# Expert search of a routed layer: pruned pair search, index one-hots on ScalarE, twelve weight chunks loaded early, gathered-row products after both searches

## The chip, the cores and the metric

One core of one Trainium2 chip. The metric is the device time of one execution in microseconds (us), median of the runs. The engines named here are TensorE (PE), VectorE (DVE), ScalarE (ACT), GpSimd (POOL) and SyncE (SP), whose queue starts most transfers; GpSimd starts the indirect ones (gathers).

## The reference, cut to what matters

The program is a transformer stack on 256 tokens (two tiles of 128) of width 1024, in fp32: one block of attention, an expert layer, then two more mixers. The change lies in the expert layer alone:

```python
def chunk_fn(xc):                                   # xc: 128 tokens
    q = (xc @ w_query).reshape(C, 8, 2, 128)
    sc = einsum('thpd,hpnd->thpn', q, sub_keys)     # 8 heads, 2 halves, 128 keys
    top_s, top_i = lax.top_k(sc, 16)                # best 16 keys of each half
    cand_s = top_s[:, :, 0, :, None] + top_s[:, :, 1, None, :]   # 16 x 16 pairs
    cand_i = top_i[:, :, 0, :, None] * 128 + top_i[:, :, 1, None, :]
    best_s, best_pos = lax.top_k(cand_s, 16)        # best 16 pairs of each head
    experts = take_along_axis(cand_i, best_pos)     # 128 experts of 16384 for each token
    gates = softmax(best_s)
    act = gelu(einsum('cd,chkd->chk', xc, expert_down[experts]))
    return einsum('chk,chkd->cd', gates * act, expert_up[experts])
```

## The kernel before, in words

The two token tiles take `expert_down` by different routes. For the second tile (index 1) the whole matrix is multiplied: 128 dense chunks of 128 experts each, 512 KB a chunk, 16 matmul records on TensorE (`Chunks.project`, L1315); ScalarE applies the gelu to four chunks at a time (`Chunks.gelu`, L1319). For the first tile (index 0) GpSimd gathers the 128 chosen rows of every token, slot by slot, 512 KB a gather (L1417), and VectorE multiplies each gathered block by the token's row and sums it (`dots`, L1604). So 128 chunks and 128 gathers of equal size pass through the transfer engines. Chunks go through a ring of six buffers, gathers through `GATHERS` = 10 buffers; a chunk is loaded when the one six before it has been projected, a gather starts when the dot ten before it is done.

`select_phase` (L1324) runs through these stages; the order on each engine is written out by hand and semaphores join them.

- Stage A: query products and scores of 16 half-heads on TensorE (`queries`, `scores_of`); ScalarE and GpSimd split the weights, SP loads them ("route", 576 KB each, L1393). VectorE follows with the search of the first tile.
- Stage B: `BEFORE` = 48 chunks on TensorE (L1468). VectorE finishes the first tile's search (`halves`: best 16 keys of two half-heads, 128 values each; `pairs`: best 16 of 256 sums, two heads at a time; `indices`: from positions to expert numbers; `choose`: releases 64 gathers), then searches the second tile with 42 dots strewn between (`DOTS_...`, L1657 to L1670). Then both tiles' index columns are turned on TensorE (L1470).
- Stage C: 16 groups. A group is one `spread` on TensorE (gates are spread over the 16384 experts by products of two one-hots, `a_one` and `a_two`, both made by VectorE in `onehots`, L1618) and `BESIDE`/16 = 2 chunks. VectorE also merges a group (L1637) and makes two dots. ScalarE keeps each spread (L1521).
- Stage D: the next 40 chunks on TensorE (L1480); VectorE makes the remaining dots, with ten `join` products between.
- Stage E: once every dot is done (`dots_done`), the gelu of the dots, one more turn of columns (L1482), 16 spreads of the first tile and the last 8 chunks. Then the second matrix, `expert_up`, begins.

The gather buffers lie in the first tile's half of the big `table`, which nothing else uses until stage E.

Of the kernel before, what the change touches and what calls it, by code (L numbers as in the profile page):

```python
# [48 lines left out]
GATHERS = 10  # L49
# [4 lines left out]
DOTS_FIRST, DOTS_HALVES, DOTS_PAIRS, DOTS_INDEX, DOTS_TURN, DOTS_GROUP = 6, 2, 3, 4, 2, 2  # L54
# [22 lines left out]
def shape_constants():  # L77
# [22 lines left out]
    def by_token(v):  # L100
        return np.ascontiguousarray(v.reshape(NT, P, HD).transpose(1, 0, 2)).astype(f)
    return {
        "c_ident": np.eye(P, dtype=f),
# [1180 lines left out]
class Chunks:  # L1284
# [3 lines left out]
    def __init__(self, nc, ctx, u, down, h, raw):  # L1288
        self.u, self.down, self.h, self.raw = u, down, h, raw
        self.landed = [ctx.enter_context(nc.semaphore(f"down_landed{b}")) for b in range(RING)]  # L1290
        self.projected = ctx.enter_context(nc.semaphore("down_projected"))
        self.taken = ctx.enter_context(nc.semaphore("down_taken"))

    def buffer(self, n):
        return (n + FIRST_FREE) % RING

    def load(self, sp, n):

        b = self.buffer(n)
        sp.dma_start(self.raw[b][:, 0:KD, :], self.down[n]).then_inc(self.landed[b], 16)  # L1300

    def half(self, pe, n, h):

        b, g, i = self.buffer(n), n // 4, n % 4
        if h == 0:
            pe.wait_ge(self.landed[b], (n // RING + 1) * 16)
            if i == 0:
                wait(pe, self.taken, g - 1)
        for k in range(KD // 2 * h, KD // 2 * (h + 1)):
            mm = pe.matmul(self.u[g % 2][:, i * P:(i + 1) * P], self.raw[b][:, k, :], self.h[:, k, P:SEQ], start=k == 0,  # L1310
                           stop=k == KD - 1, skip_group_check=True)
        if h == 1:
            mm.then_inc(self.projected, 1)
# [10 lines left out]
def select_phase(nc, d, hT, hT_at, whole, sbt, raw, landed_q, table, table_at, h_row, chunks, up_in):  # L1324
# [19 lines left out]
    match, picked = [after_ring[:, 4 * D + n * D:4 * D + (n + 1) * D].rearrange("p (s k) -> p s k", k=TOPK) for n in range(2)]  # L1344
# [6 lines left out]
    gain_row = dense[:, 72 * P:80 * P]  # L1351
    cand, crest = [dense[:, (64 + 4 * n) * P:(68 + 4 * n) * P].rearrange("p (i a b) -> p i a b", i=2, a=TOPK) for n in range(2)]
    rest, eighth = [dense[:, (60 + 2 * n) * P:(62 + 2 * n) * P].rearrange("p (i c) -> p i c", i=2) for n in range(2)]
    pos = dense[:, 58 * P:60 * P].bitcast(U32).rearrange("p (t s) -> p t s", t=NT)
    number, partf = dense[:, 57 * P:58 * P], dense[:, 56 * P:56 * P + PART]
    digits = dense[:, 56 * P + PART:57 * P].bitcast(U32)
    qh = [dense[:, (80 + 2 * b) * P:(82 + 2 * b) * P] for b in range(2)]
    a_one, a_two = [[nc.alloc_sbuf_tensor_at(f"select_{n}{b}", [P, Q, P], F32, offset=hT_at + 4 * D * (2 * i + b))[:]
                     for b in range(2)] for i, n in enumerate(("a_one", "a_two"))]
    with ExitStack() as c:  # L1360
# [10 lines left out]
        expert = sb("expert", [P, SLOTS], U32)  # L1371
        u, act_u = sb("u", [P, SLOTS]), sb("act_u", [P, SLOTS])
# [6 lines left out]
        row_high, row_low, gain_in = sem("row_high"), sem("row_low"), sem("gain_in")  # L1379
        shifted_ready, gate_exp, cols_ready, cols_turned = [sem(n) for n in ("shifted", "gate_exp", "cols", "cols_turned")]  # L1380
        chosen, dotted, dots_done, u_ready = [sem(n) for n in ("chosen", "dotted", "dots_done", "u_ready")]
        gather_in = [sem(f"gather_in{b}") for b in range(GATHERS)]
        a_one_ready, a_two_ready, g_ready, g_kept, merged, freed = [sem(n) for n in ("a_one", "a_two", "g", "g_kept", "merged", "freed")]
# [3 lines left out]
        def _(sp):  # L1387
            for n in range(RING - FIRST_FREE):
                chunks.load(sp, n)
            sp.dma_start(gain_row, d["ffn_row"].broadcast_to([P, D])).then_inc(gain_in, 16)  # L1390
# [3 lines left out]
            for n in range(RING - FIRST_FREE, NKEYS):  # L1394
                if n < RING:
                    sp.wait_ge(s_ready, HP - NW + chunks.buffer(n) + 1)
                else:
                    sp.wait_ge(chunks.projected, n - RING + 1)
                chunks.load(sp, n)
            for n in range(UP_RING):  # L1400
                sp.wait_ge(chunks.projected, NKEYS - RING + n + 1)
# [3 lines left out]
        def _(pool):  # L1405
# [15 lines left out]
        def _(pe):  # L1421
# [31 lines left out]
            def spread(t, g):  # L1453
                m = t * GROUPS + g
                pe.wait_ge(a_one_ready, m + 1)
                pe.wait_ge(a_two_ready, m + 1)
                wait(pe, g_kept, m - 1)
                wait(pe, merged, min(m - 1, GROUPS))
                for q in range(Q):
                    mm = pe.matmul(gp[m % 2][:, q, :], a_two[m % 2][:, q, :], a_one[m % 2][:, q, :], start=True, stop=True)  # L1460
# [28 lines left out]
        def _(act):  # L1489
# [12 lines left out]

            second_row_high(act, hT, whole, row_high)
# [13 lines left out]
            late = BEFORE // 4  # L1517
            for g in range(GROUPS):
# [20 lines left out]
        def _(dve):  # L1539
# [20 lines left out]
            def pairs(t, h):  # L1560

                for i in range(2):
                    dve.tensor_tensor(cand[:, i], topv[:, t, (h + i) * 2, :].unsqueeze(2).broadcast_to([P, TOPK, TOPK]),
                                      topv[:, t, (h + i) * 2 + 1, :].unsqueeze(1).broadcast_to([P, TOPK, TOPK]), ALU.add)
                dve.drain()
                top16([(cand[:, i].rearrange("p a b -> p (a b)"), crest[:, i].rearrange("p a b -> p (a b)"),
                        lambda r, at=(h + i) * TOPK: bestv[:, t, at + 8 * r:at + 8 * r + 8],
                        lambda r, at=(h + i) * TOPK: pos[:, t, at + 8 * r:at + 8 * r + 8]) for i in range(2)])

            def indices(t, n):  # L1570

                at, heads = slice(n * PART, (n + 1) * PART), slice(n * HEADS_P, (n + 1) * HEADS_P)
                dve.tensor_copy(topi[:, t, heads, :], topu[:, t, heads, :])
                for half in (1, 0):
                    if half == 1:
                        dve.tensor_scalar(digits, pos[:, t, at], TOPK - 1, None, ALU.bitwise_and)
                    else:
                        dve.tensor_scalar(digits, pos[:, t, at], 4, None, ALU.logical_shift_right)
                    dve.drain()
                    dve.tensor_copy(partf, digits)  # L1580
                    dve.drain()
                    dve.tensor_tensor(match, partf.unsqueeze(2).broadcast_to([P, PART, TOPK]),
                                      sbt["iota"][:, 0:TOPK].unsqueeze(1).broadcast_to([P, PART, TOPK]), ALU.is_equal)
                    dve.drain()
                    own = topi[:, t, n * HEADS_P + half:(n + 1) * HEADS_P:2, :]
                    dve.tensor_tensor(picked.rearrange("p (h k) a -> p h k a", k=TOPK), match.rearrange("p (h k) a -> p h k a", k=TOPK),
                                      own.unsqueeze(2).broadcast_to([P, HEADS_P // 2, TOPK, TOPK]), ALU.mult)
                    dve.drain()
                    dve.tensor_reduce(index[half][:, t, at], picked, AX.X, ALU.add)
                    dve.drain()  # L1590
# [27 lines left out]
            def onehots(t, g):  # L1618
# [9 lines left out]
                dve.tensor_tensor(a_two[b], sbt["iota"][:].unsqueeze(1).broadcast_to([P, Q, P]),  # L1628
# [405 lines left out]
```

## Time and profile before

| what | us |
|---|---|
| median of 3 runs (1544.65 to 1545.93) | 1545.24 |
| the profiled execution | 1546.06 |
| its span, first to last instruction | 1544.3 |
| mean granted TensorE clock, share of full | 0.971 |
| PE busy, whole span | 1405.4 |
| DVE busy, whole span | 1038.5 |
| ACT busy, whole span | 557.5 |
| POOL busy, whole span | 212.1 |

The span shows TensorE busy for 91% of the time. That is a mean over phases: the page's slices show where it isn't. Each column is a fortieth of the span (38.6 us); PE and DMA are busy tenths.

```profile
PE   7998998880899874999999999999999999999998
DMA  7320159996899994256656556565544444226630
```

The expert search lies in the fifth to the seventeenth column. TensorE's 0 in the tenth column and the 7 and 4 around the fifteenth are the only large holes of the program, and the transfers are nearly full on both sides of the first of them.

### The profile page before, as it was taken

What the parts mean: (1) busy time and instruction counts of PE and PEld (TensorE: products, weight loads), DVE (VectorE), ACT (ScalarE), POOL (GpSimd) and SP (SyncE); (2) the same over time, 40 slices, a digit from 0 to 9 for tenths busy, and PEclk for the clock granted to TensorE, in tenths of its full rate; (3) what the DMA queues carried; (4) which work ended last, traced back from release to release, by engine and by line L of the source; (5) the groups of instructions that cost most, each with busy time, mean ns of one, the idle gap of its engine ahead of it and who ended that gap; (6) DMA issues with size and microseconds to landing.
All of it is one profiled execution on the core that took longest, in us unless ns stands there. A gap on an engine that the chain in (4) does not pass through costs nothing. (4 is left out here: it accounts for less than half of the span.)

```text
span 1544.3 us, 24562 instructions
## 1 busy us (share of the span) xinstructions
PE 1405.4 (91%) x8327; PEld 1203.9 (78%) x8327; DVE 1038.5 (67%) x2332; ACT 557.5 (36%) x1049; POOL 212.1 (14%) x170
## 2 busy tenths in 40 slices
PE   7998998880899874999999999999999999999998
PEld 4665698870899774877777777779999999759994
DVE  4666488999999557766666676665555555247762
ACT  2433251000121001333333333346666666326651
POOL 0000182544566530000000000000000000000000
PEclk9999999995899996999999999999999999999999
DMA  7320159996899994256656556565544444226630
GB/s 295 143 124 1 64 176 350 381 409 231 294 396 399 409 409 167 73 175 190 186 185 188 189 187 183 186 195 182 179 148 151 149 149 150 90 70 202 180 95 28
DMA packets 145238, 307.16 MB, mean 199 GB/s; under 512 B 39680, under 2 KB 89344, under 8 KB 143616
## 3 DMA queue, kind: packets, MB, share of 16 engines
q1 hardware_dynamic: 126720, 238.92, 46.3%
q0 software_dynamic: 18432, 67.12, 11.3%
q8 instruction: 50, 0.82, 0.2%
q14 instruction: 36, 0.29, 0.1%
HBM read 304.72 MB, written 1.29 MB: 198 GB/s over the span
## 5 line engine op out<-in xcount | busy, mean ns | idle before, releaser
L1310 PE MATMUL plain_u<-whole,ring 128*128 128x128 f32 x2048 | 250.7, 280 | 32.1 <-DMA ring<-in_downT 26.3
L1310 PEld LDWEIGHTS plain_u<-whole,ring 128*128 128x128 f32 x2048 | 238.0, 194 | 42.8 <-DMA ring<-in_downT 36.1
L1803 ACT ACTIVATE hT_high<-ring 128x1024 fp32r<-128x1024 f32 x128 | 135.7, 1061 | 224.9 <-PE experts_acc L237 223.8
L235 PE MATMUL experts_acc<-hT_high,experts_wh 128*128 128x512 f32 x512 | 204.3, 399 | 1.5 <-DVE hT_low L1819 1.5
L237 PE MATMUL experts_acc<-hT_high,experts_wl 128*128 128x512 f32 x512 | 203.4, 397 | 0.0
L236 PE MATMUL experts_acc<-hT_low,experts_wh 128*128 128x512 f32 x512 | 203.3, 397 | 0.0
L1417 POOL DMA_INDIRECT table<-in_down_rows,select_expert x128 | 168.9, 1320 | 174.8 <-DVE select_u L1604 143.9
L1604 DVE CUSTOM_DVE_ANT_0 table<-table,h_row 128x1024 f32<-128x1024 f32 x128 | 152.5, 1223 | 44.3 <-DMA table<-in_down_rows,select_expert 42.0
L1819 DVE TENSOR_TENSOR hT_low<-ring,hT_high 128x1024 fp32r<-128x1024 f32 x128 | 156.8, 1225 | 27.4 <-ACT hT_high L1803 27.4
L235 PE MATMUL mix_a_pj<-mix_a_wh,hT_high 128*128 128x384 f32 x368 | 129.1, 351 | 0.0
L235 PEld LDWEIGHTS experts_acc<-hT_high,experts_wh 128*128 128x128 f32 x512 | 96.7, 189 | 35.1 <-issue 7.6
L237 PE MATMUL mix_a_pj<-mix_a_wh,hT_low 128*128 128x384 f32 x368 | 123.5, 336 | 0.0
L236 PE MATMUL mix_a_pj<-mix_a_wl,hT_high 128*128 128x384 f32 x368 | 123.4, 335 | 0.0
L237 PEld LDWEIGHTS experts_acc<-hT_high,experts_wl 128*128 128x128 f32 x512 | 96.8, 189 | 23.3
L236 PEld LDWEIGHTS experts_acc<-hT_low,experts_wh 128*128 128x128 f32 x512 | 97.0, 189 | 17.8
L1321 ACT ACTIVATE table<-plain_u 128x512 f32<-128x512 f32 x30 | 17.9, 597 | 214.3 <-PE plain_u L1310 181.2
L665 PE MATMUL block_pj<-block_w_raw,whole 128*128 128x384 f32 x256 | 91.1, 487 | 1.0 <-PEq L1186 1.0
L614 DVE TENSOR_TENSOR mix_a_wl<-mix_raw,mix_a_wh 128x1536 fp32r<-128x1536 f32 x46 | 80.6, 1757 | 13.9 <-ACT mix_a_wh L845 12.1
L1815 DVE CAST experts_wh<-table 128x256 fp32r (+1 forms) x128 | 37.7, 295 | 75.3 <-PE experts_acc L237 75.0
L1460 PE MATMUL select_four<-select_a_one,select_a_two 128*128 128x128 f32 x512 | 66.2, 287 | 10.5 <-DVE select_a_two L1628 10.3
L1460 PEld LDWEIGHTS select_four<-select_a_one,select_a_two 128*128 128x128 f32 x512 | 63.4, 203 | 11.7 <-issue 11.7
L236 PEld LDWEIGHTS mix_a_pj<-mix_a_wl,hT_high 128*128 128x128 f32 x368 | 69.4, 188 | 0.0
(378 smaller groups left out, 2498.5 us busy)
## 6 DMA issues: line engine op xcount, KB each, us to landing
ring<-in_downT SPq DMA_DIRECT2D x128, 512.0 KB
ring<-in_up SPq DMA_DIRECT2D x128, 512.0 KB, 3.5
mix_raw<-in_wa SPq DMA_DIRECT2D x46, 768.0 KB, 6.1
block_w_raw<-in_w SPq DMA_DIRECT2D x16, 768.0 KB, 6.2
mix_raw<-in_wb SPq DMA_DIRECT2D x16, 768.0 KB, 6.8
ring<-in_route SPq DMA_DIRECT2D x16, 576.0 KB, 3.8
wo<-in_wo SPq DMA_DIRECT2D x4, 1024.0 KB, 8.1
mix_a_w_gate<-in_wa SPq DMA_DIRECT2D x8, 512.0 KB, 7.3
```

The costliest lines, as they stand in the source:

```text
L235: pe.matmul(out, lhs[0], rhs[0], start=start, stop=False, skip_group_check=True)
L236: pe.matmul(out, lhs[0], rhs[1], start=False, stop=False, skip_group_check=True)
L237: return pe.matmul(out, lhs[1], rhs[0], start=False, stop=stop, skip_group_check=True)
L614: eng.tensor_tensor(wl[w][:, k, c], pieces.raw[w][:, k, c], wh[w][:, k, c].bitcast(F32), ALU.subtract).then_inc(lows, 1)
L665: mm = pe.matmul(dst[:, 0:3 * P], hT[:, k, chunks[i][1] * P:(chunks[i][1] + 1) * P], pieces.raw[b][:, k, :], start=k == 0, stop=k == KD - ...
L1310: mm = pe.matmul(self.u[g % 2][:, i * P:(i + 1) * P], self.raw[b][:, k, :], self.h[:, k, P:SEQ], start=k == 0, stop=k == KD - 1, skip_grou ...
L1417: pool.indirect_dma_start(gathered[s % GATHERS], None, d["down_rows"], bass.IndirectOffsetOnAxis(ap=expert[:, s:s + 1], axis=0)).then_inc( ...
L1460: mm = pe.matmul(gp[m % 2][:, q, :], a_two[m % 2][:, q, :], a_one[m % 2][:, q, :], start=True, stop=True)
L1604: dve.tensor_tensor_reduce(gathered[b], gathered[b], h_row[:], 1.0, 0.0, ALU.mult, ALU.add, u[:, s:s + 1]).then_inc(dotted, 1)
L1803: act.activation(uh[b % 2], raw_u[b], ACT.Copy).then_inc(u_high, 1)
L1815: dve.tensor_copy(wh[b % 2][:], table[:, :, n, :])
L1819: dve.tensor_tensor(ul[b % 2], raw_u[b], uh[b % 2].bitcast(F32), ALU.subtract).then_inc(u_low, 1)
```

## The change

- `pairs`: of the 256 sums of two sorted lists only 64 can be among the best 16. Four rectangles of 16, 24, 16 and 8 sums replace the square, and four heads are done together. `indices` is rewritten: a position in the 64 is mapped to its first and second key with a table of row starts, differences of neighbouring keys and a word of bit masks (two small new constants are loaded).
- `GATHERS` is 12. The first 12 chunks are loaded into the 12 gather buffers in stage A, one behind each route load; the gather that takes over a buffer waits until its chunk has been projected. The ring then starts with chunk 12.
- The row for the dots is made first, in `h_row` itself. VectorE searches both tiles before the first dot: the `DOTS_` numbers ahead of stage C are 0, and 3 in each group of stage C.
- The one-hot `a_two` is made by ScalarE (`equal`: eight Squares of 128 columns and one Relu of 1024) in all groups of stage C and in 7 of 16 of stage E, with a third buffer (`whole`'s first half); VectorE keeps the other 9.

The core of the diff:

```diff
-GATHERS = 10
+GATHERS = 12
-DOTS_FIRST, DOTS_HALVES, DOTS_PAIRS, DOTS_INDEX, DOTS_TURN, DOTS_GROUP = 6, 2, 3, 4, 2, 2
+DOTS_FIRST, DOTS_HALVES, DOTS_INDEX, DOTS_TURN, DOTS_GROUP = 0, 0, 0, 0, 3
+RECTANGLES = ((0, 0, 1, 16), (16, 1, 4, 8), (40, 4, 8, 4), (56, 8, 16, 1))
+BY_SCALAR = (0, 1, 2, 5, 8, 11, 14)
...
     def load(self, sp, n):
+        if n < GATHERS:
+            sp.dma_start(self.early[n], self.down[n]).then_inc(self.landed_early[n], 16)
...
             for hp in range(NW, HP):
                 sp.wait_ge(s_ready, hp - NW + 1)
                 sp.dma_start(raw[hp % NW][:], weights[hp]).then_inc(landed_q[hp % NW], 16)
+                chunks.load(sp, hp - NW)
...
-                wait(pool, dotted, s - GATHERS + 1)
+                if s < GATHERS:
+                    pool.wait_ge(chunks.projected, s + 1)
+                else:
+                    pool.wait_ge(dotted, s - GATHERS + 1)
...
+            def equal(m):
+                t, g = 1 - m // GROUPS, m % GROUPS
+                wait(act, g_ready, m - 2)
+                for q in range(Q):
+                    act.activation(a_two[m % 3][:, q, :], sbt["iota"][:], ACT.Square, bias=slotT[:, t, 0, g * Q + q:g * Q + q + 1],
+                                   scale=-1.0)
+                act.drain()
+                act.activation(a_two[m % 3], a_two[m % 3], ACT.Relu, bias=starts[:, TOPK:TOPK + 1], scale=-1.0).then_inc(two_by_act, 1)
...
+            act.wait_ge(slots_kept, 1)
+            for m in range(3):
+                equal(m)
...
+                if g + 3 < GROUPS:
+                    equal(g + 3)
+            for m in range(GROUPS, GROUPS + 3):
+                equal(m)
...
+                if m + 3 in by_scalar:
+                    equal(m + 3)
...
+                for at, lo, hi, width in RECTANGLES:
+                    shape = [P, four, hi - lo, width]
+                    dve.tensor_tensor(cand[:, :, at:at + (hi - lo) * width].rearrange("p i (a b) -> p i a b", b=width),
+                                      first[:, :, lo:hi].unsqueeze(3).broadcast_to(shape),
+                                      second[:, :, 0:width].unsqueeze(2).broadcast_to(shape), ALU.add)
...
-                dve.tensor_tensor(a_two[b], sbt["iota"][:].unsqueeze(1).broadcast_to([P, Q, P]),
+                if m in by_vector:
+                    dve.tensor_tensor(a_two[m % 3], sbt["iota"][:].unsqueeze(1).broadcast_to([P, Q, P]),
...
+            for n in range(2):
+                for h in range(4 * n, 4 * n + 4):
+                    halves(1, h)
                     dots(at, at + DOTS_HALVES)
                     at += DOTS_HALVES
-                pairs(1, h)
-                dots(at, at + DOTS_PAIRS)
-                at += DOTS_PAIRS
-                if h % 4 == 2:
-                    indices(1, h // 4)
-                    dots(at, at + DOTS_INDEX)
-                    at += DOTS_INDEX
+                pairs(1, n)
+                indices(1, n)
```

How the change moves instructions, at three places. SP's queue at the start of stage A, before: `ring4` and `ring5` are the two free buffers of the chunk ring, `in_downT` are the chunks, `in_route` the query weights.

```order
L1300 DMA ring4<-in_downT 128x1024
L1300 DMA ring5<-in_downT 128x1024
L1390 DMA table<-in_ffn_row 128x1024
L1393 DMA ring0<-in_route 128x1152
L1393 DMA ring1<-in_route 128x1152
L1393 DMA ring2<-in_route 128x1152
```

The same place now; `table` is a gather buffer.

```order
L1412 DMA h_row<-in_ffn_row 128x1024
L1413 DMA select_starts<-in_c_starts 128x17
L1414 DMA select_mask_word<-in_c_masks 128x1
L1417 DMA ring0<-in_route 128x1152
L1311 DMA table<-in_downT 128x1024
L1417 DMA ring1<-in_route 128x1152
L1311 DMA table<-in_downT 128x1024
```

Each of the 12 route loads has a chunk behind it; the two chunks ahead of them have moved behind the last of the pairs.

VectorE where the first tile's search ends, before; `ISA table,select_u` is a dot.

```order
L1595 SCALAR_TENSOR_TENSOR table<-select_columns_of 128x64
L1597 CAST select_expert<-table 128x64
L1655 SCALAR_TENSOR_TENSOR h_row<-x,root,table 128x1024
L1604 ISA table,select_u<-table,h_row 128x1024
L1604 ISA select_u 128x1
L1604 ISA table,select_u<-table,h_row 128x1024
```

And now:

```order
L1661 SCALAR_TENSOR_TENSOR table<-select_columns_of 128x64
L1663 CAST select_expert<-table 128x64
L1599 MAX table<-table 128x8 x2
L1602 MAX_INDEX table<-table 128x8
L1604 MATCH_REPLACE table<-table 128x128
```

The second tile's `halves` stand where the first dots stood, and no dot follows until stage C.

VectorE in one group of stage C, before:

```order
L1625 TENSOR_TENSOR select_a_one_1992<-select_coarse_of,select_fine_of 128x1024
L1628 TENSOR_TENSOR select_a_two_1994<-iota,select_columns_of 128x1024
L1637 TENSOR_TENSOR table<-table,select_four 128x48x8
L1604 ISA table,select_u<-table,h_row 128x1024
L1604 ISA select_u 128x1
L1604 ISA table,select_u<-table,h_row 128x1024
L1604 ISA select_u 128x1
```

The same group now:

```order
L1691 TENSOR_TENSOR select_a_one_1992<-select_coarse_of,select_fine_of 128x1024
L1704 TENSOR_TENSOR table<-table,select_four 128x48x8
L1670 ISA table,select_u<-table,h_row 128x1024
L1670 ISA select_u 128x1
L1670 ISA table,select_u<-table,h_row 128x1024
L1670 ISA select_u 128x1
L1670 ISA table,select_u<-table,h_row 128x1024
L1670 ISA select_u 128x1
```

`a_two` has left the group and a third dot has come in.

## Rows read from the trace of the kernel before

**Rows 1.** Windows of the search by stage; the first line names the columns.

```profile
core 0: us, PE busy (x) PEld busy (x) DVE busy (x) ACT busy (x) POOL busy (x), PEclk, DMA share, GB/s
183.00:236.00 53.00, 52.41 (x441) 51.84 (x442) 37.69 (x116) 29.42 (x63) 36.58 (x28) 1.00 0.58 186
236.00:290.00 54.00, 48.00 (x396) 46.76 (x395) 48.81 (x171) 4.53 (x7) 21.49 (x20) 0.94 0.98 369
290.00:346.00 56.00, 45.94 (x368) 42.35 (x367) 52.85 (x162) 2.98 (x5) 24.24 (x19) 1.00 1.03 409
346.00:394.00 48.00, 2.59 (x8) 1.27 (x7) 45.03 (x113) 2.30 (x3) 20.97 (x16) 0.55 0.68 245
394.00:478.00 84.00, 83.88 (x732) 83.91 (x733) 82.83 (x118) 16.01 (x23) 52.93 (x31) 0.97 0.96 359
478.00:578.00 100.00, 84.00 (x678) 77.90 (x677) 62.37 (x104) 6.67 (x11) 49.30 (x44) 1.00 1.02 407
```

**Rows 2.** Timeline of PE: start, length, instruction, count, idle before and releaser.

```profile
235.06 8.71 PE L1310 MATMUL plain_u<-whole,ring 128*128 128x128 f32 x74
...
250.50 36.44 PE L1310 MATMUL plain_u<-whole,ring 128*128 128x128 f32 x305 [1.74 <-issue]
...
383.78 0.48 PE L1451 MATMUL select_slots<-ident,select_columns_of 128*128 128x128 f32 x1 [37.74 <-DVEq L1677]
...
394.12 3.76 PE L1460 MATMUL select_four<-select_a_one,select_a_two 128*128 128x128 f32 x16 [6.64 <-DVE select_a_two L1628]
...
478.50 18.03 PE L1310 MATMUL plain_u<-whole,ring 128*128 128x128 f32 x160
...
597.40 0.48 PE L1451 MATMUL select_slots<-ident,select_gate 128*128 128x128 f32 x1 [19.22 <-DVE select_gate L1720]
...
601.52 6.32 PE L1460 MATMUL select_four<-select_a_one,select_a_two 128*128 128x128 f32 x32 [3.63 <-DVE select_a_two L1628]
```

**Rows 3.** Timeline of DVE in the first tile's search.

```profile
238.96 0.49 DVE L1546 MAX8 table<-table 128x8 f32<-128x128 f32 x2
...
241.99 0.76 DVE L1563 TENSOR_TENSOR table<-table 128x256 f32<-128x256 f32 x2
...
247.20 0.49 DVE L1546 MAX8 table<-table 128x8 f32<-128x128 f32 x2
...
260.07 0.23 DVE L1573 CAST table<-table 128x128 f32<-128x128 uint32 x1
...
269.37 0.20 DVE L1597 CAST select_expert<-table 128x64 uint32<-128x64 f32 x1
```

**Rows 4.** Timeline of DVE: a dot in stage D, and the last one.

```profile
508.61 1.23 DVE L1604 CUSTOM_DVE_ANT_0 table<-table,h_row 128x1024 f32<-128x1024 f32 x1 [1.33 <-DMA table<-in_down_rows,select_expert]
...
594.14 1.23 DVE L1604 CUSTOM_DVE_ANT_0 table<-table,h_row 128x1024 f32<-128x1024 f32 x1
```

**Rows 5.** Gather issues in 236 to 249, 490.3 to 505.8, 506 to 536 us (busy, mean).

```profile
L1417 POOL DMA_INDIRECT table<-in_down_rows,select_expert x10 | 9.5, 953 | 7.5 <-DVE select_expert L1597 4.8 <-issue 2.7
L1417 POOL DMA_INDIRECT table<-in_down_rows,select_expert x9 | 13.6, 1514 | 2.8 <-issue 2.8
L1417 POOL DMA_INDIRECT table<-in_down_rows,select_expert x16 | 15.8, 989 | 15.7 <-DVE select_u L1604 12.7 <-issue 2.9
```

**Rows 6.** Lines of ACT by form: busy, mean ns, idle before.

```profile
L1534 ACT ACTIVATE table<-select_four 128x1024 f32<-128x1024 f32 x16 | 16.4, 1024 | 33.3 <-PE select_four L1460 33.3
L892 ACT ACTIVATE block_pr<-block_pr,block_neg 128x256 f32<-128x256 f32 x32 | 16.1, 503 | 27.8 <-DVEq L1002 27.8
L866 ACT ACTIVATE block_vt<-block_pj 128x128 f32<-128x128 f32 x16 | 4.5, 282 | 0.0
L1516 ACT ACT_TABLE_LOAD x1 | 1.3, 1283 | 0.0
```

**Rows 7.** The page's DMA issues: the route loads, us to landing last.

```profile
ring<-in_route SPq DMA_DIRECT2D x16, 576.0 KB, 3.8
```

More of the change, by code:

```diff
@@ L101, in by_token @@
         return np.ascontiguousarray(v.reshape(NT, P, HD).transpose(1, 0, 2)).astype(f)
+    starts = [at + i * width for at, lo, hi, width in RECTANGLES for i in range(hi - lo)]
+    masks = sum((width - 1) << (4 * j) for at, lo, hi, width in RECTANGLES for j in range(at // 8, (at + (hi - lo) * width) // 8))
     return {
+        "c_starts": np.tile(np.array(starts + [1], f), (P, 1)),
+        "c_masks": np.full((P, 1), masks, np.uint32),
         "c_ident": np.eye(P, dtype=f),
@@ L1387, in _ @@
         def _(sp):
-            for n in range(RING - FIRST_FREE):
-                chunks.load(sp, n)
-            sp.dma_start(gain_row, d["ffn_row"].broadcast_to([P, D])).then_inc(gain_in, 16)
+            sp.dma_start(h_row[:], d["ffn_row"].broadcast_to([P, D])).then_inc(gain_in, 16)
+            sp.dma_start(starts[:], d["c_starts"]).then_inc(starts_in, 16)
+            sp.dma_start(mask_word[:], d["c_masks"]).then_inc(masks_in, 16)
             for hp in range(NW, HP):
@@ L1558, in halves, with pairs @@
                         lambda r, hp=hp: topu[:, t, hp, 8 * r:8 * r + 8]) for hp in (2 * h, 2 * h + 1)])
[L1560 to L1564, printed above, removed]
+            def pairs(t, n):
+                first, second = [topv[:, t, n * HEADS_P + half:(n + 1) * HEADS_P:2, :] for half in range(2)]
+                four = HEADS_P // 2
+                for at, lo, hi, width in RECTANGLES:
[3 more added lines that the diff above has]
+                                      second[:, :, 0:width].unsqueeze(2).broadcast_to(shape), ALU.add)
@@ L1588, in indices, with pick @@
+                first, second = [topi[:, t, n * HEADS_P + half:(n + 1) * HEADS_P:2, :] for half in range(2)]
+                by_head = [v.rearrange("p (h k) a -> p h k a", k=TOPK) for v in (match, picked)]
+                shape = [P, HEADS_P // 2, TOPK, TOPK]
+                def pick(half, of):
+                    dve.tensor_tensor(by_head[1], by_head[0], of.unsqueeze(2).broadcast_to(shape), ALU.mult)
                     dve.drain()
                     dve.tensor_reduce(index[half][:, t, at], picked, AX.X, ALU.add)
-                    dve.drain()
+                dve.tensor_copy(topi[:, t, heads, :], topu[:, t, heads, :])
@@ L1947, in build @@
                 with ExitStack() as c2:
-                    chunks = Chunks(nc, c2, plain_u, d["downT"], whole, raw)
-                    select_phase(nc, d, hT, hT_at, whole, sbt, raw, landed_q, table, table_at, h_row, chunks, up_in)
+                    early = [table[:, 0].rearrange("p n t -> p (n t)")[:, b * D:(b + 1) * D].rearrange("p (k e) -> p k e", k=KD) for b in range(GATHERS)]
+                    chunks = Chunks(nc, c2, plain_u, d["downT"], whole, raw, early)
+                    select_phase(nc, d, hT, hT_at, whole, sbt, raw, landed_q, table, table_at, h_row, chunks, gather_in, up_in)
                 c1.close()
```

138 lines of the change are left out of this document (81 added, 57 removed).

## The prediction, written before the changed kernel was run

> **What bounds the kernel now.** I read the slices of the page first, then the busy time by stage, then the timelines of TensorE, VectorE and GpSimd inside the search. The stage table [rows 1] shows two different limits. In stage A TensorE is full (52.4 of 53 us) and the transfers are at a share of 0.58. In the later part of B and in D it is the other way round: transfers at 1.02 to 1.03 and 407 to 409 GB/s, TensorE at 46 of 56 and 84 of 100 us. One block (a chunk or a gather, 512 KB) costs 0.524 MB / 409 GB/s = 1.28 us there, a chunk beside a gather 2.56. In C both are full. Between B and C lies a hole: TensorE sits idle for 37.7 us until the second tile's search has made the index columns, and the transfers fall to 245 GB/s [rows 1, 2]. Stage D ends with the gathers: each dot waits for its block (1.33 us idle before 1.23 us of work), the last starts at 594.1, and TensorE waits 19.2 us for what follows [rows 2, 4]. So what ends the search is the sum of blocks through the transfer engines plus the time in which these stood idle. The number of blocks stays at 256; the change can only close idle time, or open some elsewhere.
>
> **Stage A and B, part by part.** In A each 576 KB route load gets a 512 KB chunk behind it. TensorE's 53 us hold 16 half-heads, 3.3 us each; 1.11 MB in 3.3 us is 338 GB/s, below the 409 reached later. A route lands in 3.8 us [rows 7], of which 1.4 is its bytes, and its chunk needs 1.3 more, so it is through before the next route. I take no delay. Without that cover it would be at most 12 x 1.28 = 15 us. The two small constants and the row for the dots go ahead of the routes, where two chunks and that row stood, so nothing lands later there.
>
> Stage B is then no longer fed by what the gathers leave over: 12 chunks have landed, and only 12 gathers follow, as their buffers come free. TensorE's own price is 18.03 / 10 = 1.80 us a chunk [rows 2], so 48 end at 235.1 + 86.4 = 321.5. Not quite: TensorE ran 74 matmuls in the 8.7 us from 235.1 on, and the next long run begins only at 250.5; but for a few single ones the 6.7 us between are pauses that wait for nothing the profile shows, while the first gathers filled the transfers [rows 1, 2]. With fewer transfers there I take 1.5 us of it (ends 0 and 6.7): 323.
>
> VectorE has to be done by then. `halves` cost 3.0 us a head (238.96 to 241.99), `pairs` of two heads 5.2, of which 4.4 is the search of 256 values, `indices` with `choose` 9.3 to 9.5 [rows 3]. From 128 to 256 values the search of two lists grows by 1.4, so I put 64 values at 2.3, and four heads with four additions at 5.6 where two calls cost 10.4. `indices` keeps its six operations of 1024 elements and gains four of some 0.2 us: 9.8. The first half of tile one is choosing until about 238, as GpSimd's products slow it there as before; then four `halves`, `pairs`, `indices`, `choose`: 266; the second tile 8 x 3.0 + 2 x 15.4 = 54.8: 321. That is 2 us ahead of TensorE, which is the whole cover.
>
> From the last chunk of B to the first spread the old chain took 394.1 - 383.8 = 10.3 us with two dots of 1.2 in it, so 7.9 [rows 2, 4]. New is that the gelu of the last chunks (0.6), the table load (1.28, [rows 6]) and the exp of the gates (0.4) now stand in it, since B ends only then: 10.2. First spread and first dot at about 333.
>
> **Stage C and D.** By then 12 gathers have landed and 48 + 6 chunks. Left are 116 gathers and 72 chunks (up to chunk 125, which the ring takes in before the last gather): 188 blocks, 240.6 us at 1.28. First dot, issue and fixed latency (1.2 + 0.95 + 2.4, the last from 3.8 - 1.4) add 4.6: the last block would land at 578.2. A group of C asks for 2 + 3 blocks, 6.4 us, where TensorE needs (478.5 - 394.1) / 16 = 5.3; the twelve full buffers lend 0.8 of a block a group, so the transfers are full and VectorE is fed until the end of C. There ScalarE's `equal` hides: eight Squares at 0.28 (128 columns, no bias operand) to 0.50 us (256 columns, with one) and a Relu of about 1.05 [rows 6], 3.3 to 5.1. I take 3.5, nearer to the row of the same width. With the keep (under 1.02) and half a gelu that is 4.8 a group, and even 6.4 would be covered by the blocks. VectorE swaps one operation of 1024 columns (`a_two`) for another (a dot).
>
> The Trainium skill ("ScalarE: Activation LUTs", section "What ACT_TABLE_LOAD costs") gives an ACTIVATE with a pointer bias 280 + 0.833 N ns and an overlap of 93 ns; as an estimate from that page `equal` is 8 x 0.29 + 1.1 = 3.5, and the sum is the same.
>
> Two things keep the transfers from being full. In C they moved 359 GB/s at a share of 0.96, start included [rows 1]; I take 3 us (ends 0 and 5). And chunks and gathers share evenly while both wait, so the 40 chunks left after C take 40 gathers with them; with some 33 landed in C, 43 gathers stay behind, nine of them already queued. The last 34 go at GpSimd's pace if that is slower than 1.28: 0.95 + 0.3 = 1.25 where VectorE made no dots, 1.3 where it was half busy, 13.6 + 2.8 over 9 = 1.82 where dots stood back to back [rows 5]. Here VectorE has 1.2 of every period and a `join` now and then, so I go between: 1.45, 5.8 us more (ends -1 and 18.4). Last landing, and last dot, at 587.0, where the last dot stood at 594.1: 7.1 us gained. The `join` and the release behind it are as before.
>
> **Stage E.** The first three `a_two` are ready, one such operation, some 1.2 us, off the wait ahead of it; two of ScalarE's four later `equal` hold up a keep that a spread waits for, 0.6 us each (ends 0 and 3). Together nothing. TensorE restarts at the clock it restarts with now: it was granted 0.50 to 0.55 behind the idle stretch [rows 1], and two spreads take 6.3 us [rows 2]; the longer idle changes no row of that.
>
> Sum: 1546.06 (profiled execution, 0.8 above the median) - 7.1 = 1539.0, against the median 1538.
>
> **Rivals.**
> (1) Forecast, 0.46: 1531 to 1544.
> (2) GpSimd ends last, 0.17. In the tail of D one gather issue and one dot take turns. At 1.8 the tail costs 18.4 instead of 5.8: 1551; if issue and dot exclude each other fully, 0.95 + 1.2 = 2.15, it costs 29.6: 1562. It eats the gain from 1.66 us a gather on. For it speaks the mean of 1514 ns an issue beside dense dots, against it 989 ns beside dots at half load [rows 5].
> The Trainium skill ("SBUF — State Buffer", section "Who interferes with whom") says that VectorE and GpSimd share one pair of ports under an exclusive lock, which an instruction with two SBUF inputs holds against a GpSimd instruction that reads SBUF. By that rule the tail runs at the 2.15; the half-loaded row agrees only in part, as its issues are hardly longer than free ones.
> (3) B ends later, 0.15: pauses as before, or a search 5 us longer. The hole moves to 328: 1543 to 1544, mostly no change.
> (4) The transfers stay full to the end, 0.14: no pauses, full rate in C, a tail at 1.25: 11 to 12 less, 1526 to 1530.
> (5) The early chunks don't do what they are for, 0.08: they hold the routes up, by half of the 15 us bound: 1546 to 1552.
>
> **How the numbers follow.** A change under 0.2%, 3.1 us, can't be told from none here. Faster: 0.42 of (1), all of (4), 0.05 of (3), 0.61. Same: 0.04 of (1), 0.09 of (3), 0.04 of (2), 0.03 of (5), 0.20. Slower: 0.13 of (2), 0.05 of (5), 0.01 of (3), 0.19. The range 1527 to 1552 holds (1), (3), (5) and nearly all of (4), and the nearer end of (2).
>
> **What would show it.** In the profile after: the 48th chunk ends near 323 without DMA waits; TensorE's hole before the first spread is about 10 us, not 48; chunks end near 520 and TensorE then idles some 70 us; the last dots are 1.4 to 1.5 us apart; the last one starts near 587. Wrong: dots more than 1.7 apart at the end, routes landing later than 5 us in A, a first spread behind 338, or C's groups over 6 us with ScalarE ahead of TensorE.

## The result, and the profile after

The changed kernel took 1533.61 us (median of 5 runs, 1530.67 to 1537.41), the kernel before 1545.24 in the same comparison: ratio 0.9923, 95% interval 0.9905 to 0.9942, so 11.9 us faster. A second comparison, with its own runs of the kernel before, gave 0.9934 (0.9921 to 0.9948). Forecast were 1538 and a gain of 7.1.

The stages of the kernel after, as windows of the trace; the first five answer to [rows 1] by stage (A, B, the turn to C, C, D), the sixth is the tail, in which no chunk is left. The last three columns are granted clock, share of the transfer engines and GB/s:

```profile
183.00:236.00 53.00, 51.79 (x429) 50.75 (x430) 34.24 (x118) 28.18 (x61) 39.22 (x28) 1.00 0.86 303
236.00:322.00 86.00, 86.00 (x771) 86.00 (x772) 73.70 (x355) 8.47 (x14) 12.34 (x12) 1.00 0.85 294
322.00:333.00 11.00, 2.02 (x11) 1.42 (x11) 6.31 (x13) 6.29 (x14) 0.00 (x0) 0.62 0.29 101
333.00:423.00 90.00, 86.21 (x735) 85.00 (x735) 81.50 (x130) 66.38 (x157) 68.03 (x45) 0.97 0.97 378
423.00:525.00 102.00, 84.61 (x676) 77.83 (x674) 56.77 (x93) 17.02 (x38) 40.53 (x41) 1.00 1.03 409
525.00:587.00 62.00, 0.09 (x1) 0.00 (x0) 54.82 (x92) 0.91 (x2) 34.23 (x31) 0.54 0.94 373
```

A now moves 303 GB/s where it moved 186; B is TensorE's without a gap; the 48 us at 245 GB/s between B and C have become 11 us. From C on the transfers are nearly full. 90 x 378 + 102 x 409 + 62 x 373 GB/s is 98.9 MB, 188.6 blocks of 0.524 MB, where 188 were forecast.

TensorE's timeline after, answering to [rows 2] (start, length, what, count, idle before and who ended it):

```profile
236.40 21.60 PE L1328 MATMUL plain_u<-whole,table 128*128 128x128 f32 x192
257.84 64.48 PE L1328 MATMUL plain_u<-whole,ring 128*128 128x128 f32 x576
...
332.74 3.75 PE L1493 MATMUL select_four<-select_a_one,select_a_two 128*128 128x128 f32 x16 [5.13 <-ACT select_a_two L1544]
...
523.04 2.05 PE L1328 MATMUL plain_u<-whole,ring 128*128 128x128 f32 x16 [0.50 <-DMA ring<-in_downT]
587.45 0.48 PE L1481 MATMUL select_slots<-ident,select_gate 128*128 128x128 f32 x1 [62.37 <-DVE select_gate L1784]
590.38 3.78 PE L1493 MATMUL select_four<-select_a_one,select_a_two 128*128 128x128 f32 x16 [2.45 <-DVE select_a_one L1691]
```

The 48 chunks of B end at 322.2 (forecast 323), without the pauses of before; the first spread starts at 332.74 (forecast 333). The last chunk of D starts at 523.0 (forecast: chunks end near 520), and then TensorE idles 62 us (forecast some 70). The turn of the last columns comes at 587.45 where it came at 597.40: 9.95 of the 12.4 us between the two profiled executions. From that turn to the first instruction behind the search it takes 51.0 us where it took 52.5: 1.4. The remaining 1.0 lies behind the search, where nothing was changed.

VectorE after, answering to [rows 3, 4]: the additions of four heads, the start of `indices`, the end of the second tile's search, the sum that follows, the first dot and the last:

```profile
248.63 0.63 DVE L1619 TENSOR_TENSOR table<-table 128x64 f32<-128x64 f32 x4
...
253.36 0.23 DVE L1637 CAST table<-table 128x128 f32<-128x128 uint32 x1
...
316.30 0.42 DVE L1746 SCALAR_TENSOR_TENSOR select_columns_of<-select_columns_of 128x256 f32<-128x256 f32 x1
324.71 0.48 DVE L1749 TENSOR_REDUCE select_gsum<-select_gate 128x8 f32<-128x128 f32 x2 [7.99 <-ACT select_gate L1559]
...
332.53 1.22 DVE L1670 CUSTOM_DVE_ANT_0 table<-table,h_row 128x1024 f32<-128x1024 f32 x1
...
584.19 1.23 DVE L1670 CUSTOM_DVE_ANT_0 table<-table,h_row 128x1024 f32<-128x1024 f32 x1
```

`pairs` of four heads takes 4.7 us (253.36 - 248.63; forecast 5.6). The search is done at 316.7 (forecast 321), and VectorE then waits 8.0 us for ScalarE, whose exp of the gates stands behind B's last gelu. The last dot starts at 584.2 (forecast 587.0).

GpSimd in the tail, three of the last 24 gather issues, and the window in which they lie:

```profile
541.82 0.97 POOL L1447 DMA_INDIRECT table<-in_down_rows,select_expert  x1 [0.30 <-issue]
...
548.69 1.99 POOL L1447 DMA_INDIRECT table<-in_down_rows,select_expert  x1 [0.30 <-issue]
...
575.14 0.94 POOL L1447 DMA_INDIRECT table<-in_down_rows,select_expert  x1 [0.31 <-issue]
```

```profile
541.80:580.00 38.20, 0.00 (x0) 0.00 (x0) 37.73 (x65) 0.00 (x0) 27.25 (x24) 0.50 1.03 409
```

23 periods in 33.3 us are 1.45 us a gather, exactly the value taken. But the last issue begins 9 us ahead of the last dot, and the dots are 1.27 apart (20 from 558.87 to 584.19; forecast 1.4 to 1.5), while the transfers stay at 409 GB/s: the blocks pace the tail, not GpSimd. VectorE is close behind as a limit. It is busy 37.7 of 38.2 us there, and 20 dots back to back at 1.15 with two `join` products of 0.61 would take 24.2 of the 25.3 us.

### The profile page after: what moved, and what is told of

It reads as the page before. It is cut to its first block and busy times, and to the rows that moved or that the text cites. A ratio compares the mean times of both kernels' runs of the same rounds, so it can differ in the third digit from the quotient of the medians.

```text
span 1531.8 us, 24757 instructions
## 1 busy us (share of the span) xinstructions
PE 1395.4 (91%) x8327; PEld 1197.5 (78%) x8327; DVE 995.6 (65%) x2325; ACT 635.3 (41%) x1256; POOL 200.9 (13%) x170
## 3 DMA queue, kind: packets, MB, share of 16 engines
q0 software_dynamic: 18432, 67.12, 11.3%
## 5 line engine op out<-in xcount | busy, mean ns | idle before, releaser
L1328 PE MATMUL plain_u<-whole,ring 128*128 128x128 f32 x1856 | 221.6, 278 | 17.4 <-DMA ring<-in_downT 17.4
L1328 PEld LDWEIGHTS plain_u<-whole,ring 128*128 128x128 f32 x1856 | 212.9, 193 | 24.1 <-DMA ring<-in_downT 24.1
L1447 POOL DMA_INDIRECT table<-in_down_rows,select_expert x128 | 155.1, 1212 | 187.3 <-DVE select_u L1670 154.6
L1879 DVE CAST experts_wh<-table 128x256 fp32r (+1 forms) x128 | 37.7, 294 | 72.8 <-PE experts_acc L244 72.5
L242 PEld LDWEIGHTS mix_a_pj<-mix_a_wh,hT_high 128*128 128x128 f32 x368 | 69.3, 188 | 0.0
L244 PEld LDWEIGHTS mix_a_pj<-mix_a_wh,hT_low 128*128 128x128 f32 x368 | 69.1, 188 | 0.0
```

Of the source, the lines that this page charges most:

```text
L242: pe.matmul(out, lhs[0], rhs[0], start=start, stop=False, skip_group_check=True)
L244: return pe.matmul(out, lhs[1], rhs[0], start=False, stop=stop, skip_group_check=True)
L1328: mm = pe.matmul(self.u[g % 2][:, i * P:(i + 1) * P], rows[:, k, :], self.h[:, k, P:SEQ], start=k == 0, stop=k == KD - 1, skip_group_check ...
L1447: pool.indirect_dma_start(gathered[s % GATHERS], None, d["down_rows"], bass.IndirectOffsetOnAxis(ap=expert[:, s:s + 1], axis=0)).then_inc( ...
L1879: dve.tensor_copy(wh[b % 2][:], table[:, :, n, :])
```

## The experiments

Theory T: from the start of C a fixed number of blocks has to pass, at 1.28 us each with hardly an idle moment. Only two things then move the end: when C starts, and how many blocks are through by then. Times of different runs are compared by their ratio to the kernel before (R); 0.001 is 1.5 us. "Spread" is the start of C's first spread, "turn" that of the last columns. Both come from one traced execution each and carry its shift: in the kernels whose stage A is that of the changed one, B's first chunk starts anywhere from 235.3 to 238.2.

| kernel | median | R and 95% interval | spread | turn |
|---|---|---|---|---|
| before | 1545.24 | 1 | 394.1 | 597.4 |
| changed | 1533.61 | 0.9923 (0.9905 to 0.9942) | 332.7 | 587.5 |
| changed, again | 1533.76 | 0.9934 (0.9921 to 0.9948) | 332.7 | 586.4 |
| no early chunks | 1543.87 | 1.0000 (0.9991 to 1.0009) | 341.8 | 596.3 |
| no early chunks, gathers spaced | 1538.91 | 0.9966 (0.9954 to 0.9978) | 339.7 | 594.8 |
| 256 pairs | 1540.74 | 0.9977 (0.9966 to 0.9988) | 339.5 | 594.4 |
| one-hots on VectorE | 1535.09 | 0.9948 (0.9931 to 0.9965) | 332.2 | 587.1 |
| 6 dots in the search | 1526.85 | 0.9874 (0.9858 to 0.9889) | 334.1 | 581.6 |
| 24 dots | 1523.29 | 0.9849 (0.9834 to 0.9864) | 353.1 | 575.8 |
| 42 dots | 1513.90 | 0.9815 (0.9798 to 0.9832) | 372.5 | 567.0 |
| 42 dots, four chunks ahead | 1514.13 | 0.9787 (0.9768 to 0.9805) | 372.7 | 565.8 |
| no chunk in E | 1529.31 | 0.9907 (0.9889 to 0.9926) | 332.3 | 589.9 |
| all together | 1509.83 | 0.9778 (0.9762 to 0.9794) | 365.2 | 572.4 |

**No early chunks.** A constant `EARLY` takes the place of `GATHERS` wherever chunks are meant, and the two chunks for the free ring buffers go ahead of the routes again. The first 12 gathers then wait for no chunk (cut):

```diff
+EARLY = 0
...
-                chunks.load(sp, hp - NW)
+                if hp - NW < EARLY:
+                    chunks.load(sp, hp - NW)
...
-                if s < GATHERS:
+                if s < EARLY:
                     pool.wait_ge(chunks.projected, s + 1)
-                else:
+                elif s >= GATHERS:
                     pool.wait_ge(dotted, s - GATHERS + 1)
```

> The changed kernel without the 12 early chunks: all 128 chunks pass through the ring of six, the 12 gathers need not wait for a chunk. Theory T (C cannot start before the 48 chunks of B are done, and from C's start the rest is blocks through the transfer engines): 12 chunks now share the engines with 12 gathers, 2.56 us a pair where TensorE takes 1.80 a chunk, so B ends some 9 us later, the first spread stands at 340 to 343 where it stood at 332.7, and the time is 6 to 9 us above the changed kernel: 1540 to 1542. Rival 'moved blocks count in full': 12 x 1.28 = 15 us, 1549. Rival 'the early chunks hide nothing': the changed kernel's 1534.

Measured: the spread 9.0 us later, the turn 8.8, and R up by 0.0077 (0.0066 against the second comparison of the changed kernel), 10 to 12 us where 6 to 9 were expected: the whole gain is gone. T has the 9 us of the spread, but not by the way it named, as the timelines of TensorE and VectorE (last line) show:

```profile
243.56 0.47 PE L1329 MATMUL plain_u<-whole,ring 128*128 128x128 f32 x2 [0.27 <-issue]
...
248.54 0.37 PE L1329 MATMUL plain_u<-whole,ring 128*128 128x128 f32 x1 [1.53 <-issue]
...
253.44 77.90 PE L1329 MATMUL plain_u<-whole,ring 128*128 128x128 f32 x683 [1.03 <-issue]
...
251.39 0.49 DVE L1601 MAX8 table<-table 128x8 f32<-128x128 f32 x2 [3.78 <-issue]
```

TensorE does not wait for chunks at 2.56 us; it crawls for ten microseconds from matmul to matmul, waiting for nothing the profile shows, as before the change [rows 2], while GpSimd issues its first 12 gathers back to back. VectorE, in its search, stands still in the same stretch, 6.2 us in three pauses of the same kind. This edit undid two things, the early loads and the spacing of those gathers. So the next run took back only one.

**No early chunks, gathers spaced.** As above, but `if s < GATHERS: pool.wait_ge(chunks.projected, s + 1)` stays.

> As the run without early chunks (all 128 chunks through the ring), but each of the first 12 gathers waits for one more chunk of TensorE, as in the changed kernel. In the run without early chunks TensorE stood in pauses of 0.3 to 1.5 us between single matmuls from 243.5 to 253.4, while GpSimd issued 12 gathers back to back; the changed kernel has neither. If the burst of gathers makes the pauses (theory B), spacing removes them: the 12 chunks of lost early loading are then carried by the ring's lead, the first spread comes at 333 to 337 and the time is within 5 us of the changed kernel, 1533 to 1538. If the missing early chunks make them (theory E: the chunks are simply late), the first spread stays at 340 to 343 and the time at 1541 to 1545.

```profile
236.87 18.32 PE L1329 MATMUL plain_u<-whole,ring 128*128 128x128 f32 x160
255.68 2.05 PE L1329 MATMUL plain_u<-whole,ring 128*128 128x128 f32 x16 [0.49 <-DMA ring<-in_downT]
...
273.80 55.93 PE L1329 MATMUL plain_u<-whole,ring 128*128 128x128 f32 x496 [0.51 <-DMA ring<-in_downT]
```

The pauses are gone, at the same full transfers (1.03 at 412 GB/s from 245 to 255), so the burst made them (theory B). The shortage is not: now eight chunks come 2.56 us apart and wait for their transfer, and B ends at 329.6 instead of 331.2. Counted from its own first chunk, B takes 85.8 us in the changed kernel, 92.7 here and 96.5 with the burst: 6.9 for the shortage that T named, 3.8 more for the pauses. Against the changed kernel in the same comparison (R 0.9934) 4.9 us are lost by the medians, 8.4 by the turn: without the early loads half of the gain or more is gone. Both forecasts were half right; neither range held the spread of 339.7 or the time of 1538.9.

> The changed kernel once more, unchanged, on the same chip as the run with spaced gathers, to have both against the same runs of before: 0.9905 to 0.9942 of it, 1531 to 1536.

The changed kernel repeated its ratio within the interval.

**256 pairs**, in the changed order, with the buffers for the pairs moved to where four heads of 256 fit (cut):

```diff
-RECTANGLES = ((0, 0, 1, 16), (16, 1, 4, 8), (40, 4, 8, 4), (56, 8, 16, 1))
-PAIRS = 64
+RECTANGLES = ((0, 0, 16, 16),)
+PAIRS = 256
...
```

> The changed kernel with all 256 pairs of a head in place of the 64 candidates (one rectangle of 16 x 16), order and rest as in the changed kernel. The search of four heads should cost 10.4 us where it costs 4.7. Theory T: the second tile's search has about 8 us of slack (VectorE idles 8.0 us ahead of the gates' sum); it grows by 11.6 and the last half of the first tile by 5.8, so it ends near 334, the first spread stands near 342, and the time is 9 us above the changed kernel: 1541 to 1544. Rival 'VectorE's search is hidden behind TensorE's chunks': 1534. Rival 'the search is the path, without slack': +17, 1551.

```profile
330.65 0.48 PE L1481 MATMUL select_slots<-ident,select_columns_of 128*128 128x128 f32 x1 [8.19 <-DVEq L1741]
...
339.45 3.75 PE L1493 MATMUL select_four<-select_a_one,select_a_two 128*128 128x128 f32 x16 [5.13 <-ACT select_a_two L1544]
```

The spread moves by 6.7 us, the turn by 6.9, R by 0.0054 (8.3 us; 0.0043 or 6.6 us against the second comparison). Four heads now cost 9.3 us instead of 4.7, three such calls 14 more, and VectorE's slack hides 7 of them: the slack is real, and so is what lies beyond it. The time is just under the 1541 to 1544 expected.

**One-hots on VectorE**: `BY_SCALAR = ()`, no `equal` in C, three dots a group kept.

> The changed kernel with every index one-hot on VectorE, none on ScalarE; three dots a group stay. Theory T: VectorE's group in C costs 1.15 more, 6.6 us, which is about what its five blocks cost (6.4): C becomes VectorE's and loses 3 to 6 us of transfers, the first spread comes 2.4 earlier as it no longer waits for ScalarE, and E loses 1.4: 1536 to 1539. Rival 'ScalarE's one-hots are the main gain of C' (VectorE full in C, dots late by 16 x 1.15): +18, 1552.

R 0.9948, 0.0025 above the changed kernel with overlapping intervals: at most a few microseconds, and a little under the 1536 to 1539 expected. The first spread comes only 0.5 earlier, not 2.4, and VectorE is full in C, as the window of C shows:

```profile
332.00:419.50 87.50, 76.87 (x639) 75.12 (x640) 86.95 (x130) 14.04 (x20) 57.40 (x39) 0.96 0.95 369
```

The dots still end at the same time, as the blocks were the limit there. E loses its 1.2 us at the start (3.63 us of wait for `a_two` again). ScalarE's one-hots free VectorE, which had little to do with the freedom.

**Dots back in the search.** T's sharpest claim is that the part of the change which empties the search of dots is a loss. With 42 dots (the runs with 6 and 24 differ in these numbers alone):

```diff
-DOTS_FIRST, DOTS_HALVES, DOTS_INDEX, DOTS_TURN, DOTS_GROUP = 0, 0, 0, 0, 3
+DOTS_FIRST, DOTS_HALVES, DOTS_INDEX, DOTS_TURN, DOTS_GROUP = 6, 2, 10, 0, 3
```

> The changed kernel with 42 dots back between the steps of the second tile's search (6 ahead, 2 behind each head, 10 behind each half), rest as in the changed kernel. Theory T: C starts 42 x 1.17 less the slack of 8 later, near 374, but 42 blocks more are through by then: 146 x 1.28 + 4.6 + 3 behind 374 puts the last dot near 569 where it stood at 584: 12 to 15 us faster than the changed kernel, 1519 to 1522. Rival 'that the search goes first is where the gain comes from': it falls back to the hole of the kernel before and loses at least half of the gain, 1539 to 1545.

> The changed kernel with six dots inside the second tile's search, three behind each half. Theory T (the search ends when 188 blocks less those already through have passed from C's start on): six dots cost VectorE 7.0 us, which its idle 8.0 us ahead of the gates' sum cover, so C starts where it did (333) with six blocks fewer to come (7.7 us), and the 4.6 us in which the gathers start up again at C's begin to be hidden: 8 to 12 us faster than the changed kernel, 1521 to 1526. Rival 'the dots in the search only move VectorE's work': no change, 1533.

> The changed kernel with 24 dots inside the second tile's search: two behind each head, four behind each half. Theory T: C starts at 332.7 + 24 x 1.17 - 8 = 353, 164 blocks are left, last dot near 353 + 210 + 5 = 568: 14 to 18 us faster than the changed kernel, 1515 to 1519, between the 42 dots' 1514 and the six dots' result, as every dot beyond the slack costs 1.17 and brings 1.28. Rival 'the gain of the 42 dots grows in proportion to their number': 24/42 of 18.7, 1522. Rival 'the hole that the dots open costs more than they bring at this size': 1530 or more.

Six dots bring 0.0049 (7.6 us, a little under the 8 to 12 expected): T's six blocks of 1.28, hidden in the slack. The spread stands 1.4 later there because B's first chunk started 1.75 later in this execution (238.15); from B's end to the spread it takes 10.0 us, no longer than the 10.6 without dots. The next 18 bring 0.0025, the last 18 0.0034: 0.2 to 0.3 us a dot, as each delays C by about 1.1 and takes a block of 1.28 with it. The gain of the 24 dots over the changed kernel, 11.4 us by R, fell short of the 14 to 18 forecast; that of the 42, 16.7, lies above the 12 to 15. TensorE idles 28 us with 42 dots, and that costs nothing as long as the transfers are full. Windows of that kernel, columns as above, and TensorE's wait:

```profile
300.00:320.00 20.00, 18.93 (x160) 18.17 (x160) 19.33 (x42) 1.27 (x3) 11.85 (x8) 1.00 1.03 409
340.00:350.00 10.00, 0.00 (x0) 0.00 (x0) 9.36 (x33) 0.00 (x0) 0.00 (x0) 0.50 1.03 408
350.00:360.00 10.00, 0.00 (x0) 0.00 (x0) 9.86 (x16) 0.00 (x0) 6.22 (x4) 0.50 0.47 158
...
363.60 0.48 PE L1481 MATMUL select_slots<-ident,select_columns_of 128*128 128x128 f32 x1 [28.06 <-DVEq L1741]
```

At 340 to 350 TensorE stands still and the transfers run at 408 GB/s. From 350 on the ring and the gather buffers are full, and there the idle time does cost blocks. The last dot starts at 560.1 here, 7 us ahead of the turn: the last chunks, which wait for their transfers, end last (the final one at 564).

**Four chunks ahead**, with the 42 dots: chunks 48 to 51 before the index columns, all later ones moved up (cut).

```diff
-            for n in range(BEFORE):
+            for n in range(BEFORE + AHEAD):
                 chunks.project(pe, n)
...
```

> The 42 strewn dots, and besides that TensorE does four more chunks (48 to 51) ahead of the turn of the index columns, where it stands idle for 28 us; all later chunks move up by four. In the kernel with the 42 dots alone the transfers ran full until 350 and then fell to a share of 0.47 until 360 and 0.67 to 0.9 until 380, as the ring of six was full. Theory T: four ring buffers come free there, four blocks more pass, 4 x 1.28 = 5.1 us: 3 to 5 us faster than the 42 dots alone, 1509 to 1511. Rival 'the chunks are not what ends the search, the gathers are': no change, 1514.

The medians read alike, but this chip's kernel before took 1546.69 where the other's took 1544.34: R falls by 0.0028 (4.3 us of the 3 to 5 expected, but the intervals overlap, and the turn comes only 1.2 earlier), and that same stretch fills:

```profile
350.00:360.00 10.00, 0.00 (x0) 0.00 (x0) 9.81 (x17) 0.00 (x0) 6.15 (x4) 0.59 0.96 366
```

**Half rows** asks what would pace the tail if the blocks didn't. Each gather moves 256 KB, so this kernel leaves out half of the bytes and does not compute the layer:

```diff
-                pool.indirect_dma_start(gathered[s % GATHERS], None, d["down_rows"],
+                pool.indirect_dma_start(gathered[s % GATHERS][:, 0:D // 2], None, d["down_rows"].rearrange("n (a c) -> (n a) c", a=2),
```

> The changed kernel with gathers of half a row's bytes (the other half keeps what an earlier chunk or gather left; other rows than the chosen are read), the same 128 issues on GpSimd and the same dots. It asks what paces gathers and dots where the transfers don't. Theory T (GpSimd's issue hides beside the dots): VectorE paces, C at 5.36 a group until 419, then 80 dots of 1.15 and ten joins of 0.6, last dot near 517 instead of 584, time near 1467. Rival 'issue beside dense dots costs 1.8' (the price of my bound): 80 x 1.8, last dot near 563, 1512. Rival 'issue and dot exclude each other' (2.15): 591, no gain at all, 1540.

A single run: 1494.34 us, the last dot at 541.3, between T's 517 and the rival's 563. GpSimd, first and last of 23 issues at the end, and the window of the last stretch:

```profile
499.36 1.99 POOL L1447 DMA_INDIRECT table<-in_down_rows,select_expert  x1 [0.30 <-issue]
...
537.60 1.26 POOL L1447 DMA_INDIRECT table<-in_down_rows,select_expert  x1 [0.30 <-issue]
```

```profile
520.00:538.00 18.00, 0.00 (x0) 0.00 (x0) 15.05 (x27) 0.00 (x0) 14.96 (x11) 0.50 0.51 145
```

Here T failed: from 431 on GpSimd issues without a break, though the transfers are half idle at the end. The last 22 periods take 38.2 us, 1.74 each, all 63 since 431.45 take 1.68 each, and that is the limit. The 1.82 of [rows 5] was a bound not far off. With whole rows GpSimd's pace, 1.45 there, is hidden by the blocks queued ahead.

**No chunk in E, and all together.** In the first, TensorE does the last eight chunks in the 62 us in which it idles; the second adds 36 dots in the search and the four chunks ahead. Of the first (cut; E's chunks, their gelus and their `join` products move into D):

```diff
-TAIL = 8
+TAIL = 0
...
+            sp.wait_ge(dotted, SLOTS)
             for n in range(UP_RING):
...
```

> The changed kernel with no chunk left for stage E: TensorE does the last eight chunks ahead of E, in the 62 us in which it idles there; the four loads of the experts' weights that follow the ring wait until all dots are done. It asks whether TensorE's idle time in the tail can be used. Theory T: two more blocks pass before the last dot (2.6 us), and E loses the eight chunks of 1.79 us from its 51 us, down to where VectorE's 35 us and the latencies between engines hold it, 40 to 44: 4 to 8 us faster than the changed kernel, 1525 to 1530. Rival 'E is held by its chain of one-hot, spread and keep, not by the chunks between': 1533 to 1536.

> All that theory T points to, together: 36 dots in the second tile's search (6, two behind each head, 7 behind each half), four chunks ahead of the index columns, no chunk left for E. T: six dots fewer than in the run with four chunks ahead cost 6 x 0.1 to 0.3, two blocks more 2.6, E gains 7 to 11: 4 to 7 us below that run's 1514, 1507 to 1510. Rival 'TensorE ends last now': it idled 11 us ahead of E there, the eight chunks take 14.3 and the earlier C gives 7 back; if they don't overlap with the transfers' end, 1513 to 1516.

Without chunks E takes 45.1 us instead of 51.0, and the turn comes 2.5 later for two more blocks; R 0.9907 against 0.9923 and 0.9934, too little to be told apart, though the trace shows both parts. All together takes 1509.83, R 0.9778, the fastest of all and 2.2% below before, but within the interval of the run with four chunks ahead, and in T's range of 1507 to 1510. As its rival said, TensorE ends last, though not at the rival's 1513 to 1516: its last chunk ends 1.0 us behind the last dot, and waits for its own transfer like those before it. The blocks still pace both:

```profile
567.48 2.05 PE L1329 MATMUL plain_u<-whole,ring 128*128 128x128 f32 x16 [0.43 <-DMA ring<-in_downT]
...
572.44 0.33 PE L1483 MATMUL select_slots<-ident,select_gate 128*128 128x128 f32 x1 [2.91 <-DVE select_gate L1782]
```

TensorE's idle time ahead of the turn is 2.9 us where it was 62.

## Why the prediction was right, and where its size was off

The mechanism held: the end is C's start plus 188 blocks. C's start was forecast to 0.3 us, in part by luck: B began 1.3 later than taken, and the 1.5 us of pauses that were taken did not come. It moved the end by the same amount in the runs without early chunks and with 256 pairs (9.0 and 6.7 us of spread, 8.8 and 6.9 of turn).

- **The tail of D was mis-sized.** The step "The last 34 go at GpSimd's pace if that is slower than 1.28 ... 1.45, 5.8 us more" took the right pace and the wrong sum. The pace was picked between 1.3 and 1.82, so that it came out to the hundredth is luck. Nine gathers were already queued, 11.5 us of transfers: while GpSimd falls behind by 0.17 a gather, the transfer engines work those off. The tail costs the larger of blocks x 1.28 and issues x pace, not one plus the excess of the other. Measured: 5.8 became nothing. The same slip was in rival 2, whose 1.8 would have been nearly covered as well: 23 periods of 1.8 are 41 us, beside 42 us for the 33 blocks still to pass when the last 24 issues began.
- Rival 2's far end, issue and dot excluding each other at 2.15 us a gather, did not come. The runs show 1.45 beside dots 1.27 apart and 1.74 with half rows: some issues are stretched to 2.0, others take their free 0.94, so the exclusion is partial at most. Nor does what was cited for it go that far. The Trainium skill ("SBUF — State Buffer", section "Who interferes with whom") has an instruction with two SBUF inputs hold up a GpSimd instruction that reads SBUF, not one that only writes it, and says that a two-input `tensor_tensor` was not seen to stall DMAs. That a gather's issue falls under the lock was the prediction's own step; what stretches the single issues is not shown.
- **Idle transfers in C** were 3 us with a start of 4.6; from the first dot (332.53) to the last it took 251.7 us, 11.1 more than 188 blocks: 3.5 more than forecast, most of it in C, whose window lacks 90 x 31 / 409 = 6.8.
- **B's pauses** (1.5 taken, 0 to 6.7): none, since each first gather now waits for a chunk. VectorE's search ended 5.5 us ahead of B, not 2; that slack was worth nothing in this kernel, and 7.6 us once dots filled it.
- **Stage A**: route loads land in 4.2 us instead of 3.8 [rows 7], and B's first chunk starts 1.3 later (236.40). The early loads need not be the cause: without them, in the run with the gathers spaced, the routes took 4.9 and B's first chunk started at 236.87. Rival 5's loss did not appear.
- **E** was put at nothing: the 1.2 saved ahead of its first spread came (2.93 from turn to spread, 4.12 before), and the two holds by ScalarE's keeps cost 0.45 and 0.41 where 0.6 each were taken. The first two spreads, taken as unchanged, took 5.5 us where they had taken 6.2, and 0.5 more came off what follows them; a gain of 1.4 in all.
- `equal` takes 3.6 us (eight Squares in 2.44 and a Relu of 1.15), forecast 3.5.

Of the 4.8 us between forecast and measured gain, the tail gives 5.8, E 1.4 and C's earlier start 0.5, and the idle transfers take 3.5; the remaining 0.6 is within the runs' spread.

Not settled: what TensorE and VectorE wait for in the pauses during a burst of gathers. Only that the burst brings them was shown.

## What to carry to other kernels

Where one resource is full to the end, count what is left to pass through it at the moment it becomes full, and judge every reordering by two numbers: how late that moment is, and how much is through by then. An idle compute engine is harmless as long as this resource works; here TensorE idled 28 us in a faster kernel, and the first half of that, beside full transfers, cost nothing. A slower issuer behind a full queue costs only what the queue's lead doesn't cover.

## What the runs showed of the hardware

- Half the bytes of a gather took a little over half the transfer engines' time. From the gathers' lines of both pages (packets, MB, share of the span), changed kernel and half rows: 11.3% of 1531.8 us is 1.35 us for each of 128 whole gathers, 6.5% of 1492.5 is 0.76 for each half one. That time depends on what runs beside them: where half gathers came alone at GpSimd's pace, 145 GB/s at a share of 0.51 makes 0.92 us each.

```profile
q0 software_dynamic: 18432, 67.12, 11.3%
...
q0 software_dynamic: 10240, 33.56, 6.5%
```

- GpSimd's gather issue takes 0.94 us free, and 1.4 or 2.0 now and then beside VectorE's dots. Its mean pace from issue to issue was 1.45 beside full transfers and 1.74 at the end of the kernel with half rows.
- Twelve gathers issued in 15 us slowed TensorE to nine matmuls in ten microseconds and held VectorE up by 6.2 us, with no wait recorded; the same twelve spaced by 1.8 us or so did neither, though the transfers were as full.
